# A gMLP branch inside a transformer layer: two weight slices placed in parked memory, branch units reordered by token block, one block's norm moved to VectorE

### What does this kernel compute?

```python
x = x + 0.5 * g0 * swiglu(modulate(rmsnorm(x), sh0, sc0), w_ffn1...)
h = modulate(rmsnorm(x), sh1, sc1)
proj = h @ w_in                                     # q, k, v, u, gv and two gates
gu = gelu(proj[u]);  gv = gelu(proj[gv]);  gates = sigmoid(proj[gate])

def spatial_gating(u, v, ln_g, ln_b, w_s, b_s):     # in chunks of 128 tokens
    v = layernorm(v, ln_g, ln_b)
    f = einsum('gts,bnsgc->bntgc', tril(w_s), v) + b_s
    return u * f

y_a = diff_attention(q, k, v, ...) @ w_a_proj
y_b = spatial_gating(gu, gv, ...) @ w_b_proj
merged = gates[0] * y_a + gates[1] * y_b
x = x + g1 * (merged @ w_o)
x = x + 0.5 * g2 * swiglu(modulate(rmsnorm(x), sh2, sc2), w_ffn2...)
```

### What does the change do?

- The list of branch units goes by token block within two pairs of weight slices: slices 0 and 1 over all four blocks, then slices 2 and 3.
- Slices 0 and 1 get slots 4 and 5 in the room of the parked `x` (blocks 2 and 3). They are loaded once all norms have read `x`. The buffer `qfb` moves below them. The order of slices in the other four slots changes with that.
- Six gating tiles at the front keep two `u` units each, tiles 6 to 9 get one branch unit, tiles 10 and 11 the last four `u` units, tiles 12 to 15 a branch unit, and two more stand among the last spatial matmuls.
- Block 2's norm (number 6) is multiplied, scaled and shifted on VectorE in a loop of its own, with semaphores of its own, and block 3's norm begins two units earlier.
- `u` and branch projections share two PSUM banks through one ring in the order of the list.

```diff
     return np.ascontiguousarray(W[:, c0:c1].reshape(8, 128, n).transpose(1, 0, 2).reshape(128, 8 * n))
 
 
-Q_PLAN = {3: [("u", 0), ("b", 0), ("att", 0), ("att", 2), ("att", 4), ("att", 6), ("a", 2)],
-          0: [("u", 1), ("b", 1), ("att", 1), ("att", 3), ("att", 5), ("att", 7), ("a", 3)],
-          1: [("gv", 0), ("b", 2), ("a", 0), ("wo", 0)],
-          2: [("gv", 1), ("b", 3), ("a", 1), ("wo", 1)]}
+Q_PLAN = {3: [("u", 0), ("b", 2), ("a", 0), ("a", 2)],
+          0: [("u", 1), ("b", 3), ("a", 1), ("a", 3)],
+          1: [("gv", 0), ("att", 0), ("att", 2), ("att", 4), ("att", 6), ("wo", 0)],
+          2: [("gv", 1), ("att", 1), ("att", 3), ("att", 5), ("att", 7), ("wo", 1)],
+          4: [("b", 0)], 5: [("b", 1)]}
...
     return offs, o
 
 
+B_UNITS = [(i, T, dd) for i0 in (0, 2) for T in range(4) for i in (i0, i0 + 1) for dd in range(2)]
 Q_ORDER = (7, 0, 6, 1, 5, 2, 4, 3)
 UNITS = (("q", 3), ("k", 0), ("k", 1), ("k", 2), ("k", 3), ("q", 0), ("q", 2), ("q", 1))
...
     out = []
     after = {0: [("sq", 6, 0, 3)], 1: [("sq", 6, 3, 6)], 2: [("sq", 6, 6, 8), ("mod", 5, 4, 5)],
-             3: [("mod", 5, 5, 6), ("sum", 6), ("rs", 6)], 4: [("mod", 5, 6, 7)], 5: [("mod", 5, 7, 8)],
-             6: [("mod", 6, 0, 1), ("sq", 7, 0, 2)], 7: [("mod", 6, 1, 2), ("sq", 7, 2, 4)],
-             8: [("mod", 6, 2, 3), ("sq", 7, 4, 6)], 9: [("mod", 6, 3, 4), ("sq", 7, 6, 8)],
-             11: [("mod", 6, 5, 6), ("sum", 7), ("rs", 7)], 13: [("mod", 6, 7, 8), ("mask",)],
-             14: [("mod", 7, 0, 1)], 15: [("mod", 7, 1, 2)]}
+             3: [("mod", 5, 5, 6), ("sum", 6), ("rs", 6)], 4: [("mod", 5, 6, 7)],
+             5: [("mod", 5, 7, 8), ("sq", 7, 0, 2)], 6: [("sq", 7, 2, 4)], 7: [("sq", 7, 4, 6)], 8: [("sq", 7, 6, 8)],
+             9: [("sum", 7), ("rs", 7)], 11: [("mod", 7, 0, 1)], 12: [("mod", 7, 1, 2)],
+             13: [("mod", 7, 2, 4), ("mask",)], 14: [("mod", 7, 4, 5)], 15: [("mod", 7, 5, 6)]}
     for n in range(16):
         out.append(("u", n))
-        out += after.get(n, [("mod", 6, n - 6, n - 5)])
+        out += after.get(n, [])
     for tt in range(16):
+        at = 16 + 2 * (tt if tt < 6 else tt - 4)
         for half in range(2):
-            if tt < 8:
-                out.append(("u", 16 + 2 * tt + half))
+            if tt < 6 or tt in (10, 11):
+                out.append(("u", at + half))
             out.append(("gv", tt, half))
-        if tt < 3:
-            out.append(("mod", 7, 2 + 2 * tt, 4 + 2 * tt))
+        if tt < 2:
+            out.append(("mod", 7, 6 + tt, 7 + tt))
         if tt == 1:
             out.append(("bsm",))
         if tt >= 1:
             out.append(("nv", tt - 1))
-        if 10 <= tt < 15:
-            out.append(("b", tt - 10))
+        if 6 <= tt < 10:
+            out.append(("b", tt - 6))
+        elif tt >= 12:
+            out.append(("b", tt - 8))
         if tt >= 2:
             out.append(("f", tt - 2))
-    out += [("nv", 15), ("b", 5), ("f", 14), ("f", 15)]
+    out += [("nv", 15), ("b", 8), ("f", 14), ("b", 9), ("f", 15)]
     t = T0
-    for n in range(6, 32):
+    for n in range(10, 32):
         out.append(("b", n))
         if 13 <= n < 31:
             out.append(("turn", t))
...
     G_STEPS = gmlp_steps()
     A_STEPS = last_steps(NS)
     fbank, fbefore = zip(*(ffn_banks(s) for s in F_STEPS))
+    ubank, ubefore = ring_table([k for k in G_STEPS if k[0] in ("u", "b")], (0, 1))
     pbank, pbefore = ring_table(p_order, (6, 7))
     fixes = []
...
         fslot = [view(W_OFF + i * 12288, BF16, 6144) for i in range(3)]
         qslot = [view(W_OFF + i * 8192, BF16, 4096) for i in range(4)]
+        qslot += [view(X_OFF + 32896 + i * 8192, BF16, 4096) for i in range(2)]
         ada_w = [view((H_OFF if k < 4 else P_OFF) + 8192 * (k % 4), BF16, 4096) for k in range(18)]
         q_place = {key: (s, n) for s, keys in Q_PLAN.items() for n, key in enumerate(keys)}
...
         kTs = [room.take(BF16, S) for _ in range(2)]
         VW = 130
         vhs = [room.take(BF16, 16 * VW).rearrange("p (t e) -> p t e", e=VW) for _ in range(2)]
+        qfb = [room.take(F32, TB) for _ in range(4)]
         Eb = [room.take(BF16, 1024).rearrange("p (m q) -> p m q", m=2) for _ in range(4)]
         tb_ = [room.take(F32, 128) for _ in range(4)]
...
         def w8(ap, n):
             return ap.rearrange("p (k n) -> p k n", k=n)
 
+        def norm_index(N):
+
+            return N - 4 if N < 6 else N - 5
+
+        def h_ready(T):
+            return (s_h6, 8) if T == 2 else (s_h, 8 * norm_index(4 + T) + 8)
+
         def qk_done(n):
...
             ro = norm_room[k]
             pool.wait_ge(s_rs, N + 1)
             for c in range(NCH):
-                n = 8 * (N - 4) + c
+                n = 8 * norm_index(N) + c
                 if n >= 2:
                     pool.wait_ge(s_h, n - 1)
...
             pool_q(pool, ("gv", 0))
             pool_q(pool, ("gv", 1))
             for key in G_STEPS:
-                if key[0] == "rs":
-                    pool_norm(pool, key[1])
+                if key == ("rs", 7):
+                    pool_norm(pool, 7)
+                    pool.wait_ge(s_n6, 8)
+                    pool.wait_ge(s_sq, 64)
+                    pool.wait_ge(s_nx, 24)
+                    pool.wait_ge(s_xs[2], 16)
+                    pool.wait_ge(s_xs[3], 16)
+                    pool_q(pool, ("b", 0))
+                    pool_q(pool, ("b", 1))
                 elif key[0] == "gv" and key[2] == 1:
                     pool_ln(pool, key[1])
-                    if key[1] == 7:
+                    if key[1] == 11:
                         pool.wait_ge(s_um, 32)
-                        pool_q(pool, ("b", 0))
-                        pool_q(pool, ("b", 1))
+                        pool_q(pool, ("b", 2))
+                        pool_q(pool, ("b", 3))
                     if key[1] == 15:
                         pool.wait_ge(s_gvm, 32)
-                        pool_q(pool, ("b", 2))
-                        pool_q(pool, ("b", 3))
-                elif key == ("b", 8):
-                    pool.wait_ge(s_gb, 8)
-                    pool.wait_ge(s_yb, 8)
-                    pool_q(pool, ("att", 0))
-                elif key == ("b", 17):
-                    pool.wait_ge(s_gb, 16)
-                    pool.wait_ge(s_yb, 16)
-                    pool_q(pool, ("att", 1))
+                        pool_q(pool, ("att", 0))
+                        pool_q(pool, ("att", 1))
                 elif key == ("turn", T0):
                     pool.wait_ge(s_f, 32)
...
                     pool_turn(pool, key[1])
             pool.wait_ge(s_ya, 8)
             pool.wait_ge(s_ga, 8)
-            pool_q(pool, ("wo", 0))
+            pool_q(pool, ("a", 2))
             pool.wait_ge(s_ya, 16)
-            pool_q(pool, ("wo", 1))
+            pool.wait_ge(s_ga, 16)
+            pool_q(pool, ("a", 3))
             pool.wait_ge(s_ya, 24)
             pool_ffn(pool, 1, 0)
...
                 elif key[0] == "D":
                     pe_down(pe, f, key[1], key[2])
 
+        def pe_ubank_free(pe, key):
+            old = ubefore[key]
+            if old is None:
+                pe.wait_ge(s_silu[0], 88)
+            elif old[0] == "u":
+                pe.wait_ge(s_u, old[1] + 1)
+            else:
+                pe.wait_ge(s_mb, old[1] + 1)
+
         def pe_u(pe, n):
             T, c = divmod(n, 8)
...
             if n in (0, 4):
                 pe.wait_ge(*q_loaded(key))
             if c == 0:
-                pe.wait_ge(s_h, 8 * (T + 1))
-            if n >= 2:
-                pe.wait_ge(s_u, n - 1)
-            else:
-                pe.wait_ge(s_silu[0], 88)
+                pe.wait_ge(*h_ready(T))
+            pe_ubank_free(pe, ("u", n))
             for kc in range(NCH):
-                mm = pe.matmul(psum[:, n % 2, :], w[:, kc, (c % 4) * 128:(c % 4 + 1) * 128], hb[T][:, kc, :],
+                mm = pe.matmul(psum[:, ubank[("u", n)], :], w[:, kc, (c % 4) * 128:(c % 4 + 1) * 128], hb[T][:, kc, :],
                                start=(kc == 0), stop=(kc == NCH - 1))
             mm.then_inc(s_um, 1)
...
                 mm.then_inc(s_f, 1)
 
         def pe_b(pe, n):
-            i, T, dd = n // 8, (n % 8) // 2, n % 2
+            i, T, dd = B_UNITS[n]
             key = ("b", i)
             wp, wg = w8(q_slot(key)[:, 0:2048], 8), w8(q_slot(key)[:, 2048:4096], 8)
-            if n % 8 == 0:
+            if T == 0 and dd == 0:
                 pe.wait_ge(*q_loaded(key))
             if n >= 2:
                 pe.wait_ge(s_tb, n - 1)
@@ -913,13 +935,10 @@
                 mm = pe.matmul(psum[:, 2 + n % 2, :], wg[:, kc, dd * 128:(dd + 1) * 128], hb[T][:, kc, :],
                                start=(kc == 0), stop=(kc == NCH - 1))
             mm.then_inc(s_gb, 1)
-            if n >= 2:
-                pe.wait_ge(s_mb, n - 1)
-            else:
-                pe.wait_ge(s_u, 31 + n)
+            pe_ubank_free(pe, ("b", n))
```

(46 more changed lines are left out.)

### Where does the old version spend its time?

How to read it: one execution, slowest core, us unless ns; L and a number is a source line. 1 busy time by engine, 2 the same in 40 slices (tenths; PEclk the granted TensorE clock), 3 DMA queues, 4 the chain that set the end, 5 groups by cost and what they waited for, 6 DMA issues and landing times.

```text
span 1948.9 us, 36820 instructions; the slowest of 8 cores (1945.5 to 1948.9 us)
## 1 busy us (share of the span) xinstructions
PE 1824.9 (94%) x11876; PEld 902.7 (46%) x11876; DVE 1085.3 (56%) x2257; ACT 768.0 (39%) x1182; POOL 269.7 (14%) x343
## 2 busy tenths in 40 slices
PE   3699999999989989989999999889999999999998
PEld 1244444444434444455565556544444444444443
DVE  0566666666534762256666656643444566666666
ACT  5511111111296423678887888761137111111110
POOL 2000000000053210022222322220026000000000
PEclk7799999999999999999999999989999999999999
DMA  9945333345250230030000001104213111221104
GB/s 241 172 69 89 55 55 55 59 78 92 65 180 17 44 60 17 1 61 19 18 19 2 18 19 24 24 25 128 55 44 65 33 33 33 47 51 33 33 1 173
DMA packets 19669, 112.37 MB, mean 58 GB/s; under 512 B 2936, under 2 KB 4000, under 8 KB 11424
## 3 DMA queue, kind: packets, MB, share of 16 engines
q0 software_dynamic: 11184, 82.84, 23.2%
q1 hardware_dynamic: 8304, 27.16, 4.0%
HBM read 167.66 MB, written 16.78 MB: 95 GB/s over the span
## 4 chain that ended last, share of the span: by engine, by line
PE 76%; ACT 7%; issue 6%; DVE 6%; DMA 2%; POOL 1%; DVEq 0%; another core or an unknown queue 0%; ACTq 0%; POOLq 0%
PE psum L836 15%; PE psum L822 15%; PE psum L816 15%; PE psum L1033 4%; ACT arena L1247 3%; PE psum L975 3%; PE psum L1102 3%; PE psum L1085 3%; PE psum L922 3%; PE psum L1073 3%; PE psum L913 3%; PE psum L1009 3%; PE psum L884 2%; DMA arena<-wblob 2%; PE psum L865 2%
## 5 line engine op out<-in xcount | busy, mean ns | idle before, releaser
L1368 DVE SCALAR_TENSOR_TENSOR arena<-psum,arena 128x512 f32<-128x512 f32 x704 | 478.1, 743 | 0.3 <-DVE arena L1327 0.2
L1190 ACT ACTIVATE arena<-psum 128x512 f32<-128x512 f32 x176 | 104.9, 596 | 755.5 <-PE psum L816 755.4
L816 PE MATMUL psum<-arena 128*128 128x512 bf16 x1408 | 337.5, 381 | 15.4 <-ACT arena L1173 6.1
L836 PE MATMUL psum<-arena 128*128 128x512 bf16 x1408 | 335.9, 379 | 3.0 <-ACT arena L1146 1.3
L822 PE MATMUL psum<-arena 128*128 128x512 bf16 x1408 | 336.1, 382 | 0.0
L1357 DVE TENSOR_TENSOR arena<-arena,psum 128x512 bf16<-128x512 f32 x176 | 121.0, 688 | 354.2 <-PE psum L822 311.2
L1247 ACT ACTIVATE arena<-psum 128x1024 bf16<-128x1024 f32 (+1 forms) x288 | 273.4, 974 | 79.0 <-PE psum L1009 76.7
L816 PEld LDWEIGHTS psum<-arena 128*128 128x128 bf16 x1408 | 137.0, 98 | 184.1 <-issue 25.0
L836 PEld LDWEIGHTS psum<-arena 128*128 128x128 bf16 x1408 | 135.4, 98 | 175.9 <-issue 18.1
L822 PEld LDWEIGHTS psum<-arena 128*128 128x128 bf16 x1408 | 138.7, 98 | 168.5 <-issue 5.0
L1033 PE MATMUL psum<-arena 128*128 128x129 bf16 x2176 | 178.9, 223 | 17.3 <-DVE arena L1475 15.7
(11 more groups left out here) (112 smaller groups left out, 1827.3 us busy)
## 6 DMA issues: line engine op xcount, KB each, us to landing
arena<-wblob POOLq DMA_DIRECT2D x33, 1024.0 KB, 18.5
arena<-wblob POOLq DMA_DIRECT2D x21, 1536.0 KB, 13.3
arena<-xT POOLq DMA_DIRECT2D x4, 2048.0 KB, 20.8
xspill<-arena SPq DMA_DIRECT2D x4, 2048.0 KB, 7.0
arena<-xspill SPq DMA_DIRECT2D x4, 2048.0 KB, 13.1
outT<-arena SPq DMA_DIRECT2D x32, 256.0 KB, 2.5
arena<-wblob POOLq DMA_DIRECT2D x8, 768.0 KB, 7.8
arena<-ebscr SPq DMA_DIRECT2D x128, 4.0 KB
```

Source lines behind the costliest of these rows:

```text
L816: mm = pe.matmul(psum[:, j, :], wg[:, kc, j * 128:(j + 1) * 128], hb[T][:, kc, :], start=(kc == 0), stop=(kc == NCH - 1))
L836: mm = pe.matmul(psum[:, bank, :], wd[:, jj, d * 128:(d + 1) * 128], hid[:, jj, :], start=(jj == 0), stop=(jj == 1))
L1190: act.activation(fr[f].sg[key[2]][:], psum[:, key[2], :], AF.Silu).then_inc(s_silu[f], 1)
L1368: dve.scalar_tensor_tensor(xb[T][:, d, :], psum[:, fbank[f][("down", i, d)], :], ffn_hg[f][:, d:d + 1], xb[T][:, d, :], ALU.mult, ALU.add) ...
```

### How long did it take before?

| | |
|---|---|
| time, median of 3 runs | 1950.83 us (lowest 1950.23) |
| the profiled execution's own time | 1950.47 us |
| its span on the profiled core | 1948.9 us |
| TensorE busy | 1824.9 us, 94% of the span |
| VectorE, ScalarE, GpSimd busy | 1085.3, 768.0, 269.7 us |
| chain that ended last: TensorE, ScalarE, VectorE | 76%, 7%, 6% |
| mean granted TensorE clock, this core | 0.980 |
| a 1 MB weight slice in the output stage (near 1340 us), issue to landing | 8.8 us |

### What was expected?

TensorE was taken to set the time between the first feed-forward block and the attention, so gains come only from its holes: 4 + 2 + 6.5 = 12.5 us, giving 1938 us, between 1931 and 1946.

### Faster or slower?

Change in run time: -0.51%.

The changed kernel takes 1941.72 us (median of 5 runs, lowest 1940.74) against 1950.83 us before. The ratio is 0.9949, 95% interval 0.9935 to 0.9963: faster by about 9 to 10 us, half a per cent. These medians and those given with the experiments are over all executions, but some, two of the changed kernel's five among them, were in a slower state in which the cores of a die show a lower clock, and without these the medians are 1950.53 us before, 1940.80 us changed, and 1950.53, 1950.44, 1946.76, 1942.97 and 1935.89 us for the five experiments in their order. The profiled core's span goes from 1948.9 to 1939.3 us, and the mean over the eight cores from 1947.2 to 1937.0 us.

What follows compares the result with a forecast made beforehand.

Steps and rivals of the forecast that it cites:

- the first term: 550 to 600 us: block 2's norm leaves ScalarE, which hands TensorE's two PSUM banks back late; 4 of 7.2 us gained.
- The second term: 650 to 670 us: two gating tiles without a unit beside them each get one; 2 us gained.
- The third term: 700 to 719 us: block 3's first projection waits for the last gated tile; block 2 units there gain 6.5 us.
- The way to a slower kernel: Eight gating tiles delayed 2 us each by Tanh and VectorE's work, ScalarE crowded by block 3's norm: 1955 us; no separate chance.

Runs made afterwards that it cites:

- the five experiments: Changed kernel with, in order: old places slice by slice; old places by token block; two units behind the last tile; block 2's norm back; two norms' roots made Identity.

### Why was the prediction right, and where it was wrong?

**The measured outcome and its main cause.** The kernel went from 1950.83 to 1941.72 us, and it did so because branch units now stand beside those gating tiles that had none, so that TensorE works while VectorE and the layer norm's chain finish a tile. TensorE's waits in front of the spatial matmuls fell from 7.2 to 0.3 us. Three runs show that it is the places. With order and places as before, but with the new weight slots and the norm on VectorE, the kernel took 1950.61 us. With the new order by token block in the old places it took 1950.64 us. With only the two units among the last spatial matmuls moved behind them it took 1947.24 us. So these two units carry 5.5 to 6.0 us, and the other places 3.4 to 3.7 us. The gains are not independent: moving block 2's norm brought nothing to the kernel's time with the old places, and putting it back in the changed kernel cost 2.0 us. The order by token block should be needed for the new places: slice by slice, the seventh unit already asks for the last gated tile, so no ten units could stand in front of it. The two extra slots should be needed too: in the kernel before, the first branch slices are loaded into slots that the last `u` units read, and these now stand behind four branch units. Both points are read from the dependences and were not tried.

**The total and the direction were right**, 1938 us forecast and 1941.72 measured, inside the range, with 9.1 us of the 12.5 us that had been summed. That TensorE bounds the stage and time comes only out of its holes held as well. That the total came so near is in part luck: the first term was 3.0 us too large, and the second and third together were 1.9 us too small.

**The first term, 4 us from taking block 2's norm off ScalarE between 550 and 600 us, was mis-sized: it is 1.0 us.** The prediction had counted 4 of the 7.2 us that TensorE was not busy, and had left 3.2 us for the turn into the stage and the table loads. It saw ScalarE busy for 29.46 us of 30 and took its work as what held TensorE back. But ScalarE's work was spread, and two PSUM banks cover most of it. In the kernel before, TensorE's waits in this stretch were 1.29, 1.09, 0.15, 2.44, 0.34 and 1.58 us. All but 0.49 us of these, 6.4 us, come where ScalarE loads its activation table for a reciprocal root or back for the Gelu, 1.28 us for each load. With the change they are 1.30, 1.07, 0.15, 2.44 and 1.35 us. The norm's writes had stretched the pace of some units: forty matmuls in a row took 9.06 us before, where they take 8.79 in the changed kernel, and the wait of 0.34 us went. This alone was to be had. With the two remaining roots made into Identity, the waits of 2.44 and 1.35 us went, the stretch became 4.1 us shorter, and the kernel took 1935.94 us: 5.1 us of table loads taken off ScalarE gave four times what 6.5 us of writes had given. With block 2's norm put back where it was, the stretch grew by 1.2 us and the kernel took 1943.75 us.

The Trainium skill, "ScalarE: Activation LUTs", section "What ACT_TABLE_LOAD costs", gives about 1283 ns for a load and some 1380 ns for a drain that comes with it. The trace agrees with the first number (1283 ns mean). It shows no drain of such a length: in the changed kernel a write ends at 568.37 us, the load starts at 568.39 and the Ln at 569.69 us.

**The second term, 2 us for the two bare tiles near 660 us, was right.** TensorE's busy time there went from 17.84 to 20.00 us in 20. The new places of the middle tiles, without the two units at the end, shorten the way from the first gating tile to the last branch unit from 232.8 to 230.5 us.

**The third term, 6.5 us between 700 and 719 us, was too small in the stage and wrong in its reason.** The prediction read the chain that ended last, saw a branch projection of token block 3 released by the gating, and put the hole down to that wait. That wait was 0.7 us. The hole lay in front of it, where TensorE waited 5.1 us before the spatial matmuls of the last tiles and then ran eight matmuls at half the clock. These waits came from the same chain through VectorE, so the sum was near, but the remedy is another: with only the order changed, so that no unit of block 3 stood there, nothing was gained. The 1.7 us left for VectorE's pace were not needed either; TensorE waits 0.27 us at the last tile. From the first gating tile to the last branch projection the two units at the end bring 8.0 us (230.5 to 222.5 us), and the change as a whole 10.4 us, where the second and third terms were 8.5 us together.

**What the sum left out: 0.8 us are given back behind the stage.** From the last branch projection to the first values matmul the cores take 7.9 us in the mean instead of 7.0. TensorE pauses 2.3 us there in both kernels, for the last Tanh and its product. Before, the granted clock stayed at 1.00 behind this pause on three of eight cores (0, 3 and 5), and the way took 6.1 to 6.2 us on them. In the changed kernel it fell on all eight, and the way took 7.3 to 8.2 us. On the profiled core eight matmuls behind the pause took 2.99 us instead of 1.90. With the two units moved behind the last spatial matmuls and the same pause, seven of eight cores kept the clock. What decides on which cores it falls stays open. So does the cause of the 0.8 us: counted up to the output projection, the cores of the kernel before took 586.3 to 586.5 us without the fall and 585.9 to 587.1 us with it, so the fall alone does not explain them.

The Trainium skill, "TensorE: Matmul & The Clock Gate", section "What's actually happening", says that a monitor sets the clock between half and full by how busy the engine has lately been. The trace shows these two levels: on core 1 of the changed kernel TensorE is busy throughout from 812 to 817 us at a granted clock of 1.00, pauses, and has 0.50 from 819.9 to 826 us and 1.00 again from 827 to 835 us. These are the levels of 2.4 and 1.2 GHz.

**The way to a slower kernel did not come about.** It had been that the branch units' Tanh between the Gelus delays the gating tiles. If it did, the delay did not reach TensorE, which is busy 99.82 of 100 us from 600 to 700 us. Nor were the later weight loads waited for: after 545 us TensorE waits for a weight load on none of the eight cores.

### What carries over to other kernels?

An engine that is busy 98% of a stretch need not be what its consumer waits for: look at each wait of the bounding engine and at what the releasing engine did in the microseconds before it; here that was loading tables more than the work that was taken away. When a chain through other engines ends each tile, give every tile its own piece of independent work, the last ones above all. The order of the work must make enough of it ready by then, but the order alone, without the places, brought nothing here. A wait that the chain shows last can be short, with the hole in front of it.

### What did the runs show that was not expected?

- A wait removed in front of a matmul can be spent at a lower clock. With the units by token block in the old places a wait of 1.13 us was gone, but the same eight matmuls took 2.77 us instead of 1.89, and the next unit started no earlier. Seven of eight cores showed this; on the one where these matmuls took 1.89 us the stretch from the first gating tile was 1.1 to 1.6 us shorter than on the others.
- Idle time just before the spatial matmuls costs more than itself. With the two units moved behind the last of them, 5.9 us of waits in four pieces came with eight matmuls at 3.55 instead of 1.89 us behind them, and the stage was 8.0 us longer, of which 5.5 us were left at the end of the kernel.
- The clock's fall at the attention's start was made good later. In the kernel before, the three cores without a fall took 580.2 to 580.3 us from the first values matmul to the output projection, the other five of the same execution 578.5 to 579.5 us. Together with the way to the first values matmul, both groups took about the same. Why was not looked into.
